# Smallest expert ahead of the largest, a 23rd weight slot, and the mixing products of the last two row tiles issued earlier on PE

**Trace summary.** One profiled execution on the slowest core, in us unless ns is written; L12 is line 12 of the kernel. 1 busy time (PEld: TensorE's weight loads), 2 busy tenths in 40 slices (PEclk: granted clock), 3 DMA queues, 4 the chain that ended last, 5 costly groups with the idle time before them and its releaser, 6 DMA issues.

```text
span 1756.7 us, 48721 instructions
## 1 busy us (share of the span) xinstructions
PE 1481.8 (84%) x19899; PEld 832.5 (47%) x19899; DVE 776.8 (44%) x1872; ACT 302.8 (17%) x844; POOL 530.6 (30%) x532
## 2 busy tenths in 40 slices
PE   4899998689648999999898998988978978986781
PEld 2356554364335555555554545554544534542340
DVE  4857365453365444444443433433433423422225
ACT  4121265342101111111111111110101100100000
POOL 3085999108002323222232222222211212211110
PEclk9997999899868999998999999998988988987885
DMA  9442224763761704478869999999999999999997
GB/s 270 151 49 48 86 47 98 261 200 107 299 254 43 309 20 164 163 291 322 344 269 403 358 407 368 354 408 408 408 408 408 408 408 408 408 409 409 408 408 295
DMA packets 141907, 495.58 MB, mean 282 GB/s; under 512 B 20216, under 2 KB 24580, under 8 KB 137744
## 3 DMA queue, kind: packets, MB, share of 16 engines
q1 hardware_dynamic: 128960, 469.60, 70.9%
q0 software_dynamic: 8416, 19.33, 3.1%
q10 hardware_dynamic: 4432, 5.25, 0.9%
HBM read 474.18 MB, written 17.84 MB: 280 GB/s over the span
## 4 chain that ended last, share of the span: by engine, by line
PE 53%; DMA 22%; SPq 15%; DVE 5%; issue 2%; ACT 2%; POOL 0%; ACTq 0%; POOLq 0%; DVEq 0%
PE bank L1789 30%; DMA w_ring<-mlp_w 17%; SPq L422 14%; PE bank L1506 5%; PE bank L1669 3%; PE bank L1594 2%; DMA ada_slab<-ada_w 2%; PE bank L1498 2%; DMA ada_half<-ada_w 2%; PE bank L1808 1%; PE bank L1781 1%; PE bank L1603 1%; PE bank L1769 1%; DVE final_acc L1421 1%; PE bank L1698 1%
## 5 line engine op out<-in xcount | busy, mean ns | idle before, releaser
L1789 PE MATMUL bank<-w_ring,xs_T 128*32 128x256 f32 x10240 | 620.9, 394 | 67.7 <-DMA w_ring<-mlp_w 67.5
L1789 PEld LDWEIGHTS bank<-w_ring,xs_T 128*32 128x32 f32 x10240 | 330.0, 113 | 319.9 <-DMA w_ring<-mlp_w 108.6
L643 POOL DMA_INDIRECT xs<-h_rows,row_idx x82 | 189.3, 2309 | 847.7 <-DVE row_idx L1349 817.4
L1789 PE MATMUL bank<-w_ring,act_T 128*32 128x256 f32 x5120 | 338.2, 402 | 56.1 <-DMA w_ring<-mlp_w 55.9
L1789 PEld LDWEIGHTS bank<-w_ring,act_T 128*32 128x32 f32 x5120 | 154.3, 114 | 175.3 <-DMA w_ring<-mlp_w 55.7
L1367 DVE TENSOR_SCALAR glu<-bank 128x128 f32<-128x128 f32 x160 | 46.6, 291 | 402.9 <-PE bank L1789 402.9
L945 DVE TENSOR_TENSOR slot_onehot<-iota_slots,slots 128x2048 bf16<-128x2048 f32 x83 | 189.3, 2281 | 0.0
L922 ACT ACTIVATE sigmoid<-glu 128x128 f32<-128x128 f32 x160 | 48.9, 306 | 536.2 <-DVE glu L1367 466.9
L926 ACT ACTIVATE act_T<-bank 128x128 f32<-128x128 f32 x160 | 44.3, 277 | 518.1 <-PE bank L1808 518.1
L664 POOL DMA_INDIRECT ys_rows<-y_rows_sb,row_idx x80 | 82.3, 1029 | 144.2 <-DVE y_rows_sb L945 141.9
L1344 DVE TENSOR_REDUCE row_idx_f<-bank 128x1 f32<-128x2 f32 x82 | 13.0, 159 | 209.0 <-PE bank L1769 209.0
(11 more groups left out here) (336 smaller groups left out, 1534.6 us busy)
## 6 DMA issues: line engine op xcount, KB each, us to landing
w_ring<-mlp_w SPq DMA_DIRECT2D x384, 1024.0 KB
ada_half<-ada_w SPq DMA_DIRECT2D x16, 1024.0 KB, 5.0
dense_ring<-w_in SPq DMA_DIRECT2D x4, 2048.0 KB, 14.6
final_rows<-ys_rows SPq DMA_DIRECT2D x4, 2048.0 KB, 14.4
dense_ring<-ada_w SPq DMA_DIRECT2D x3, 2048.0 KB, 29.3
w_out<-w_out SPq DMA_DIRECT2D x2, 2048.0 KB, 10.6
x_all<-x SPq DMA_DIRECT2D x2, 1024.0 KB, 14.3
ada_slab<-ada_w SPq DMA_DIRECT2D x1, 2048.0 KB, 40.3
```

The source lines that it names most:

```text
L643: pool.indirect_dma_start(out=xs[:], out_offset=None, in_=h2_v, in_offset=bass.IndirectOffsetOnAxis(ap=idx[:, 0:1], axis=0), bounds_check= ...
L1789: last = mm(bk[BLK * j:BLK * j + BLK, 0:ZW], x(h0 + i), w[:, i, ZW * j:ZW * j + ZW], start=False, stop=(stop and i == 1))
```

**Old kernel.**

| what | value |
|---|---|
| time, median of 3 runs | 1764.86 us (1756.4 to 1767.21) |
| the profiled execution's own time | 1758.43 us |
| its span in the profile | 1756.7 us |
| PE busy | 1481.8 us (84%) |
| DVE busy | 776.8 us (44%) |
| POOL busy | 530.6 us (30%) |
| ACT busy | 302.8 us (17%) |
| weight ring loads | 384 of 1024.0 KB |
| chain that ended last | PE 53%, DMA 22%, SyncE's queue 15%, DVE 5% |
| PE idle before the up products, ended by weights | 67.5 us |
| PE idle before the down products, ended by weights | 55.9 us |

**Task.**

```python
mix = jnp.concatenate([a_out, s_out], axis=-1) @ w_out[l]
x = x + g1 * mix
h2 = rms_norm(x, norm2_w[l]) * (1.0 + sc2) + sh2
x = x + g2 * moe(h2, ...)          # below

logits = (ht @ router_w + router_b).astype(jnp.float32)
top_vals, top_idx = lax.top_k(logits, TOP_K)         # 4 of 32
gates = jax.nn.softmax(top_vals, axis=-1)
# rows sorted by expert, each expert's rows in blocks; for each block:
z = xb @ w1 + b1                                     # w1: 1024 x 2048
x_glu = jnp.minimum(z[..., ::2], SWIGLU_LIMIT)
x_lin = jnp.clip(z[..., 1::2], -SWIGLU_LIMIT, SWIGLU_LIMIT)
act = x_glu * jax.nn.sigmoid(SWIGLU_ALPHA * x_glu) * (x_lin + 1.0)
ys = act @ w2 + b2                                   # w2: 1024 x 1024
```

**Patch.**

- The ring gets a 23rd slot, at 120 KB, where the tiles `lin`, `act_T`, `glu`, `sigmoid` and `gate2_quarters` lay; they move to other places, and so do `final_x1` and the packed small tiles.
- Only expert 0 keeps its place. The other 31 are put in the order smallest, largest, second smallest, second largest, and so on (`is_lt` in place of `is_gt`, `FIXED` in place of 2).
- The list of experts in order is worked out inside `order_positions`, ahead of the last tile's choice; chunks 12 and later are loaded by that list, so they wait for it. The rows of gate 2 (`g2q`) are loaded after chunk 20.
- On PE, `mix(2)` and `mix(3)` are issued ahead of `h2_turn(0)` and `h2_turn(1)`.
- ACT's and PE's waits for the block ends are renumbered; one semaphore of the first stage is merged with another.

```diff
 GW = ZW // 2
 AH = GW // P
 THR = S // BLK
+FIXED = 1
 EPS = 1e-6
 LAMBDA_INIT = 0.8 - 0.6 * math.exp(0.0)
 C1, C2 = 6.28125, 0.0019350051879882812
...
 SLABS = 12
 CPE = 12
 W1P = 8
-SLOTS_KIB = (132, 140, 64, 72, 32, 40, 0, 8, 16, 24, 172, 180, 80, 88, 156, 164, 96, 104, 112, 48, 56, 148)
+SLOTS_KIB = (132, 140, 64, 72, 32, 40, 0, 8, 16, 24, 172, 180, 80, 88, 156, 164, 96, 104, 112, 48, 56, 148, 120)
 SLOTS = len(SLOTS_KIB)
 UNUSED = 4096.0
 SBUF0 = 16512
...
         ordm = at("order_onehot", 153.5, [P, E, E], BF16)
         lessm = at("order_less", 196, [P, E, E], BF16)
-        lin = at("lin", 120, [P, 2, GW])
-        actT = at("act_T", 121, [P, 2, AH, P])
-        glu = at("glu", 122, [P, 2, GW])
-        sg = at("sigmoid", 123, [P, 2, GW])
-        g2q = at("gate2_quarters", 124, [P, ZW])
+        lin = at("lin", 197, [P, 2, GW])
+        actT = at("act_T", 128, [P, 2, AH, P])
+        glu = at("glu", K0 + 0.5 + 0.0625, [P, 2, GW])
+        sg = at("sigmoid", K0 + 1.5 + 0.0625, [P, 2, GW])
+        g2q = at("gate2_quarters", 129, [P, ZW])
         bsrc = at("b_src", 172, [96, 3072])
         bcat = at("b_cat", 188, [96, 3072], BF16)
         selE = at("expert_sel", 194, [96, E, BLK], BF16)
...
         ohs = at("slot_onehot", 198, [P, NT * TOPK, P], BF16)
         xs = at("xs", 202, [P, ZW])
         xT = at("xs_T", 203, [P, XH, P])
-        iotab = at("iota_slots", K0 + 2.25, [P, P])
+        iotab = at("iota_slots", K0 + 2.75, [P, P])
         fing = at("final_rows", 0, [P, 16, D])
-        fx1 = at("final_x1", 172, [P, NT, D])
+        fx1 = at("final_x1", 96, [P, NT, D])
         facc = at("final_acc", 80, [P, NT, D])
         bank = [ctx.enter_context(nc.psum_tensor(f"bank{i}", [P, 512], F32)) for i in range(8)]
...
                 chunk(n)
             sp.wait_ge(s["mix_mm"], 2 * NT)
             sp.wait_ge(s["x1_ready"], NT)
+            sp.wait_ge(s["blocks_ready"], 1)
+            expert = sp.value_load(eat[0:1, 1:2], min_val=0, max_val=E - 1)
             for n in range(12, 16):
-                chunk(n)
+                chunk(n, expert)
             sp.wait_ge(s["h2_tr"], NT)
             sp.wait_ge(s["h2_ready"], NT)
-            for j in range(TILES):
-                sp.dma_start(g2q[BLK * j:BLK * j + BLK], dram["mod_rows"][0, 3 * D + ZW * j:3 * D + ZW * j + ZW]
-                             .partition_broadcast(BLK)).then_inc(s["mod_loaded"], 16)
             sp.wait_ge(s["x1_stored"], 16 * NT)
             for k in range(2):
                 sp.wait_ge(s[f"h2_stored{k}"], 32)
             for n in range(16, 21):
-                chunk(n)
+                chunk(n, expert)
             sp.wait_ge(s["blocks_ready"], 3)
+            for j in range(TILES):
+                sp.dma_start(g2q[BLK * j:BLK * j + BLK], dram["mod_rows"][0, 3 * D + ZW * j:3 * D + ZW * j + ZW]
+                             .partition_broadcast(BLK)).then_inc(s["mod_loaded"], 16)
             for n in range(21, SLOTS):
-                chunk(n)
-            expert = None
+                chunk(n, expert)
             for n in range(SLOTS, E * CPE):
                 e, c = (n - SLOTS) // CPE, (n - SLOTS) % CPE
                 if c == 0 or n == SLOTS:
                     last_block = sp.value_load(nbi[0:1, E + e:E + e + 1], min_val=0, max_val=MAXB - 1)
-                if n >= 2 * CPE and n % CPE == 0:
+                if n % CPE == 0:
                     expert = sp.value_load(eat[0:1, n // CPE:n // CPE + 1], min_val=0, max_val=E - 1)
                 sp.wait_ge(s["w_used"], last_block * CPE + (c + 1))
                 chunk(n, expert)
...
             x1_root(3)
             h2_out(3)
-            act.wait_ge(s["blocks_ready"], 2)
+            act.wait_ge(s["blocks_ready"], 3)
             n_blocks = act.value_load(nbi[0:1, E - 1:E], min_val=1, max_val=MAXB)
             def x_out(v):
...
             def order_positions():
                 dve.wait_ge(s["part_mm"], 1)
-                n = E - 2
+                n = E - FIXED
                 ch(dve.tensor_scalar(R[6], bank[7][:, 6 * E:7 * E], float(E), None, ALU.mult))
                 ch(tt(R[7], R[6], iotaE[:], ALU.subtract))
                 cmp = lessm[:, 0:n, 0:n]
-                ch(tt(cmp, bc(R[7][:, 2:E], 1, n, [P, n, n]), bc(R[7][:, 2:E], 2, n, [P, n, n]), ALU.is_gt))
-                ch(dve.tensor_reduce(R[5][:, 2:E], cmp, AX.X, ALU.add))
-                ch.free(dve.tensor_scalar(posn[:, 2:E], R[5][:, 2:E], 2.0, 2.0, ALU.mult, ALU.add))
-                ch(dve.tensor_scalar(R[6][:, 2:E], R[5][:, 2:E], -2.0, 2.0 * E - 3.0, ALU.mult, ALU.add))
-                ch.free(dve.tensor_copy(posn[:, 0:2], iotaE[:, 0:2]))
-                ch(tt(posn[:, 2:E], posn[:, 2:E], R[6][:, 2:E], ALU.min))
+                ch(tt(cmp, bc(R[7][:, FIXED:E], 1, n, [P, n, n]), bc(R[7][:, FIXED:E], 2, n, [P, n, n]), ALU.is_lt))
+                ch(dve.tensor_reduce(R[5][:, FIXED:E], cmp, AX.X, ALU.add))
+                ch.free(dve.tensor_scalar(posn[:, FIXED:E], R[5][:, FIXED:E], 2.0, float(FIXED), ALU.mult, ALU.add))
+                ch(dve.tensor_scalar(R[6][:, FIXED:E], R[5][:, FIXED:E], -2.0, 2.0 * E - 1.0 - FIXED, ALU.mult, ALU.add))
+                ch.free(dve.tensor_copy(posn[:, 0:FIXED], iotaE[:, 0:FIXED]))
+                ch(tt(posn[:, FIXED:E], posn[:, FIXED:E], R[6][:, FIXED:E], ALU.min))
+                ch(tt(ordm[:], bc(posn[:], 1, E, [P, E, E]), bc(iotaE[:], 2, E, [P, E, E]), ALU.is_equal))
+                ch(tt(lessm[:], ordm[:], bc(iotaE[:], 1, E, [P, E, E]), ALU.mult))
+                ch(dve.tensor_reduce(eatf[:], lessm[:], AX.X, ALU.add))
+                dve.tensor_copy(eat[:], eatf[:]).then_inc(s["blocks_ready"], 1)
             def order_matrices():
-                ch.free(tt(lessm[:], bc(posn[:], 1, E, [P, E, E]), bc(posn[:], 2, E, [P, E, E]), ALU.is_lt))
-                ch(tt(ordm[:], bc(posn[:], 1, E, [P, E, E]), bc(iotaE[:], 2, E, [P, E, E]), ALU.is_equal))
+                ch(tt(lessm[:], bc(posn[:], 1, E, [P, E, E]), bc(posn[:], 2, E, [P, E, E]), ALU.is_lt))
             dve.wait_ge(s["norm_router_loaded"], 64)
             dve.wait_ge(s["mod_loaded"], 32)
             ch(dve.scalar_tensor_tensor(mod[:, 2], mod[:, 2], 1.0, n2w[:], ALU.add, ALU.mult))
             dve.wait_ge(s["consts2"], 1)
-            dve.tensor_scalar(selE[:, 0:2], bc(iotaE[0:96, 0:2], 2, BLK, [96, 2, BLK]), pm[0:96, 0:1], None,
+            dve.tensor_scalar(selE[:, 0:FIXED], bc(iotaE[0:96, 0:FIXED], 2, BLK, [96, FIXED, BLK]), pm[0:96, 0:1], None,
                               ALU.is_equal).then_inc(s["sel_ready"], 1)
             dve.wait_ge(s["s_sq"], 5)
             ch(dve.reciprocal(rs[:, 1, :], rs[:, 0, :]))
...
                 ch.free(tt(prod[:, TOPK * t:TOPK * t + TOPK], oh4[:, t], bc(slotE[:, t], 1, TOPK, [P, TOPK, E]), ALU.mult))
             ch.sync()
             dve.tensor_reduce(dslot[:], prod[:], AX.X, ALU.add).then_inc(s["blocks_ready"], 1)
-            dve.wait_ge(s["blocks_ready"], 1)
+            dve.wait_ge(s["blocks_ready"], 2)
             dve.wait_ge(s["bias_ready"], 2)
             def block_ends():
                 ch.free(tt(R[2], R[4], R[0], ALU.add))
-                ch.free(tt(lessm[:], ordm[:], bc(iotaE[:], 1, E, [P, E, E]), ALU.mult))
                 ch.sync()
                 ch(tt(ordm[:], ordm[:], bc(R[2], 1, E, [P, E, E]), ALU.mult))
                 ch(dve.tensor_reduce(R[3], ordm[:], AX.X, ALU.add))
...
             def experts_in_order():
-                ch(dve.tensor_reduce(eatf[:], lessm[:], AX.X, ALU.add))
-                ch.sync()
-                dve.tensor_copy(eat[:], eatf[:]).then_inc(s["blocks_ready"], 1)
-                dve.tensor_scalar(selE[:, 2:E], bc(eatf[0:96, 2:E], 2, BLK, [96, E - 2, BLK]), pm[0:96, 0:1], None,
+                dve.tensor_scalar(selE[:, FIXED:E], bc(eatf[0:96, FIXED:E], 2, BLK, [96, E - FIXED, BLK]), pm[0:96, 0:1], None,
                                   ALU.is_equal).then_inc(s["sel_ready"], 1)
             def slots(v):
...
             pe.wait_ge(s["s_act"], 4)
             mix(0)
             mix(1)
+            mix(2)
             h2_turn(0)
-            mix(2)
+            mix(3)
             router(0)
             h2_turn(1)
-            mix(3)
             router(1)
             h2_turn(2)
             router(2)
...
             rows(1)
             rows(2)
             x_turn(1)
-            pe.wait_ge(s["blocks_ready"], 2)
+            pe.wait_ge(s["blocks_ready"], 3)
             start = 0
             for e in range(E):
-                if e == 2:
+                if e == FIXED:
                     pe.wait_ge(s["sel_ready"], 2)
                 end = pe.value_load(nbi[0:1, e:e + 1], min_val=e + 1, max_val=MAXB)
                 with pe.Fori(start, end) as b:
```

More of the change, by code:

```diff
@@ L210, in program @@
         rw = pack("router_w", [P, KT, E])
+        tri = pack("tri", [P, P], BF16)
+        onb = pack("ones_bf", [P, P], BF16)
+        ones = pack("ones", [P, P])
         rb = pack("router_b", [P, E])
```

(9 more changed lines are left out.)

**After the run.** The kernel now needs 1.4% less time.

The changed kernel takes 1741.06 us (median of 4 runs, 1732.65 to 1742.87) against 1761.11 us for the kernel before on the same chip. The ratio is 0.9863, with a 95% interval of 0.9836 to 0.9891: 1.4% faster, 20 us at the medians. The forecast was 1704 us with a range down to 1686 and up to 1724, so the direction was right and the size was not: a third of the 60 us came. The profiled execution took 1740.97 us (before: 1758.43), so the two traces differ by 17.5 us in span.

The account below looks back on a forecast made before the run. The prediction took the expert loop as bound in turns by PE and the weight stream; 50 us from shorter stops, 3 from the 23rd slot and 7 from the mixing products sum to 60 us, giving 1704 us, range 1686 to 1724.

Parts of the forecast that it names:

- shorter stops of the weight stream: Expert loop: smallest expert before the largest cuts stops behind the first burst from 154 us to about 104, 50 us.
- the 23rd slot: Weight ring: one more chunk loaded ahead gives 3 us.
- the mixing products: Tiles 2 and 3 on PE: issued ahead of the turns, about 10 us off, less some 3 us for the early expert order.
- Working out the list of the experts ahead of the last choice: Chain before the first expert: ordering the experts earlier costs some 3 us; one step of it took 1.23 us.
- The chunks of the second expert now wait for that list: Weight stream: chunks 12 to 15 wait for the expert's number but are needed only after expert 0's four blocks, costing nothing.
- The forecast's way to a slower kernel: Sort holds back chunks 12 to 21, gate rows queue, first block 15 us late: 1775 us; slower by over 1%, chance 0.02.
- the size of the stops in the weight stream: Expert loop, laid by hand at 2.75 us a chunk: stop 630 to 690 us, stop to 778, then 10, 10 and 2 us.
- the reason given for the order: Expert loop: the largest expert's nine blocks now follow 24 freed chunks instead of 12, so the stops shrink by 50 us.
- its likeliest error: End of the expert loop: one block more or less behind the last chunk, 12 us.

**Why the prediction was right on the direction and wrong on the size.**

The forecast was 60 us: 50 from shorter stops of the weight stream by the new order of the experts, 3 from the 23rd slot, 7 from the mixing products. The medians gave 20 us (1761.11 to 1741.06 us). The direction was right, but mostly by a term that made up 7 of the 60 us; the term of 50 gave next to nothing in the time.

Two words are used below. A stop is a stretch in which no slot of the ring is free, so that no weights are loaded. The stream leg is the time from the start of the first expert to the landing of the last weight chunk.

**The main cause of the measured gain is the place of the mixing products on PE**, which the forecast had as a side term. With the products of tiles 2 and 3 put back behind the turns, and nothing else undone, the kernel took 1754.38 us, a ratio of 0.9955 to the kernel before where the whole change has 0.9863; that is 0.92%, or 16 us of the 20. A pair of kernels with 22 slots gives the same: 0.9893 with the products early and 0.9989 with them late, 0.96%. Put on one after another, the new order with its early list gives 0.11%, the 23rd slot 0.34% and the place of the products 0.92%, together the 1.37% of the whole change, and only the last step is clear of the intervals. In the traces the leg from the first mixing row to the first expert is 14.2 us shorter by it (88.0 to 73.8). The mechanism was the forecast one: PE no longer runs 8.4 and 7.9 us of products between one tile's turn and the next tile's rows. The size was off (10 us forecast, 14 measured), although an 8.0 us wait for the store of a tile's rows appeared in the gap.

**Working out the list of the experts ahead of the last choice costs about what was said, 4 us** (3 forecast). With the products put back, the leg from the first mixing row to the first expert took 88.0 us against 83.8 us in the kernel before; the three steps of the list take 3.7 us on the chain. So 14 - 4 = 10 us of that stage stay. The chunks of the second expert now wait for that list, which was forecast to cost nothing; it cost at most 1 us: the first expert's four blocks took 52.7 us against 51.7 us before. The forecast's way to a slower kernel (the rows of gate 2 queue behind the weight chunks, and the first block is 15 us late) is faintly there: their transfer is on the chain for 12.2 us, but most of it ran beside the first block's products, and the block took only 1.1 us longer.

**The step that failed first is the size of the stops in the weight stream.** The forecast laid them out as 60, 22, 10 and 10 us and a last one of 2; the trace shows 60, 26, 18 and 16 us. The stream leg became 29.9 us shorter, where 50 + 3 were forecast. The mis-sized term is the time until the next large expert's first block can end. From a large expert's last block on, 13 chunks have to land for it: one for the small expert between them and twelve for the large one. At the forecast's 2.75 us a chunk that is 36 us. In the trace the first of them landed 6.5 us behind the first product of the nine-block expert's last block, and the thirteenth 41.4 us behind it. So the distance from one large expert's last block to the next one's was 93, 82 and 82 us, where the forecast's stops and bursts make 88, 76 and 76 us, 17 us in all. In the kernel before it was 81.5 and 80.5 us between experts of the same sizes (six to five blocks, five to five), so there was nothing to gain there. For the kernel before the forecast used the measured stops, and for the changed one a refill at full pace; the difference of the two methods was booked as gain. Another 2 us of the 50 are a slip: the five stops of the kernel before, 76, 41, 15, 15 and 5 us, add up to 152 us and not to 154. The last 4 of the 23 us between 53 and 29.9 stay open.

**The second is the tail.** The tail is the time from the last chunk's landing to the end. The new order leaves an expert of two blocks in the last place where the old one had one block, and the weight stream never stops at that point, so the second block runs behind the last chunk with nothing beside it. From the last chunk to the end took 52.6 us instead of 38.5. With the last expert swapped for one of one block the kernel took 1724.5 us, a ratio of 0.9767 instead of 0.9863, and 38.6 us behind the last chunk. The forecast named this as its likeliest error, at 12 us, and left it out of the sum, though the block counts of the trace before and the formula for the places would have given it.

**So the order gives little on the whole.** With the old order in the changed kernel the stream leg is 24.4 us longer and the tail 14.2 us shorter; the time was 1748.63 us, a ratio of 0.9899 to the kernel before, whose interval (0.9843 to 0.9955) overlaps that of the changed kernel. The new order with its early list alone took 1762.44 us against 1762.65 us for the kernel before. Also the reason given for the order, that the chunks of two experts and not of one are loaded while the nine-block expert runs, names the smaller part: with the largest expert first and the smallest behind it, the long stop of 75 us stayed and the stream leg was only 7.5 us longer than in the changed kernel. The other 16.9 us come from no longer having the nine-block expert, which the kernel before kept in its place, right ahead of the six-block one.

**The 23rd slot** was forecast at 3 us, one chunk more in hand. Without it the ratio was 0.9893 instead of 0.9863, and in the pair with the products put back 0.9989 instead of 0.9955, 5 to 6 us each time but inside the intervals. The stream leg is 10.0 and 7.2 us longer without it in the two pairs, one trace each, so in the stream it is worth more than one chunk.

**The rest of the difference between the two profiled executions** lies ahead of the mixing rows. The first of them came 8.3 us later in the trace of the changed kernel: 5 us by the end of the attention stage, whose instructions the change leaves as they are, and 3 us around the first mixing product. In both stretches PE's granted clock was lower (the last column but two). Before, then after:

```profile
300.00:400.00 100.00, 79.74 (x553) 47.75 (x554) 48.70 (x96) 42.24 (x89) 16.20 (x34) 0.91 0.70 228
440.00:460.00 20.00, 14.95 (x42) 6.94 (x42) 7.20 (x12) 3.23 (x10) 0.00 (x0) 0.99 0.92 339
```

```profile
300.00:400.00 100.00, 78.83 (x542) 47.50 (x543) 45.80 (x90) 40.31 (x87) 11.85 (x12) 0.86 0.64 200
440.00:460.00 20.00, 20.00 (x64) 11.02 (x63) 6.70 (x9) 2.17 (x4) 1.01 (x3) 0.83 0.68 240
```

Six more traces are of kernels with the changed code up to there. One of them (the changed kernel with a ring of 22) has the earlier pace, 0.91 from 300 to 400 us and its first mixing row at 449.9 us, against 448.2 in the kernel before. The other five have 0.86 to 0.88 and their first mixing row at 456.3 to 457.3 us. So the changed code can run at the earlier pace. Whether it does so more seldom than the code before, of which there is one trace, stays open, and some 8 us hang on it. The legs measured from the first mixing row are the ones to compare.

**What to carry to other kernels.**

When work comes in uneven pieces over a stream of constant rate, lay out both the kernel before and the changed one by the same rule, and take the refill of a buffer from a measured one (first landing and pace), not from size over bandwidth. Look at the last piece by itself: what the order leaves behind the last transfer is paid in full, and a small piece there gave 14 us for one swap. On an engine that serves a chain of tiles in turn, products that are ready early should not stand between one tile's hand-over and the next tile's start. The page Perfetto Trace Analysis of the Trainium skill, section Optimization Strategy, says that performance may be improved by interleaving regimes whose most contended engine differs. The traces agree for the time from the first expert to the last chunk's landing, which was 24.4 us shorter in the new order, where a one-block expert, which uses its twelve chunks once, stands on both sides of the nine-block one, during which PE was busy all the time and the stream stood still. The new order with its early list alone left the kernel's time unchanged (a ratio of 0.9989).

**What the runs showed of the hardware.**

The weight stream held 408 GB/s for 500 us on end in the kernel before (1200 to 1700 us), with one core running. The page HBM Reference of the Trainium skill, in its section Specifications (TRN2), gives about 425 GB/s for a core that streams alone; the measured pace is 4% under it, with the gathers and scatters of rows in the same stretch.

A burst after a stop did not start at full pace. Behind the changed kernel's stop of 60 us the first 1 MB chunk landed 5.2 us after it was issued (701.65 to 706.85 us). The second landed 4.5 us after the first with 23 slots (2.7 us with 22 slots at the same place), and the thirteenth 40.1 us after the first was issued, 3.1 us a chunk, where the steady 408 GB/s make 2.6 us. So the thirteenth of 13 chunks landed only 1.3 us sooner than the fourteenth of 14 with 22 slots (41.4 and 42.6 us behind the first product of the last block). Why the second landing is late was not tried and stays open.
